# Cross-attention probabilities of a decoder layer: transposed by DMA in place of TensorE and ScalarE

## The diff under test

The eight TensorE transposes of a score tile, the PSUM bank that they write and the copy from that bank to PX by ScalarE are taken out. In their place one DMA on the queue of SyncE reads the tile of PEX (128 x 1024, bf16) and writes it transposed into PX. The scheduler is told 400 ns for its issue and 256 KB for its transfer; its other rules stay.

```diff
     def xattn(post, pump):
         bks = Banks(P, 2)
-        bkt = Banks(P)
         bko = Banks(P)
...
-                b = bkt.next()
-                bv = banks[b][:, :].bitcast(BF16)
-
-                def tr(e, bv=bv, pe_=pe_):
-                    ins = None
-                    for c in range(KC):
-                        ins = e.transpose(bv[:, c * 128:(c + 1) * 128], pe_.ap[:, c * 128:(c + 1) * 128], identb.ap)
-                    return ins
-                P.add("pe", tr, reads=pe_.hs + identb.hs, writes=[hbk[b]], cost=8 * 64)
                 px = PX.v((tb % 2) * KC * TB, KC, TB)
-                src = bv.rearrange("p (c t) -> p c t", c=KC)
-                act(px.ap[:, :, j * 128:(j + 1) * 128], src, AF.Copy, [hbk[b]], px.hs, D)
+                d = px.ap[:, :, j * 128:(j + 1) * 128]
+                P.add("sp", lambda e, d=d, pe_=pe_: e.dma_start_transpose(out=d, in_=pe_.ap), reads=pe_.hs, writes=px.hs,
+                      cost=400, dma=128 * 4 * MEM * 2)
```

## The program it belongs to

```python
hq = rmsnorm(x, xattn_norm[l])
m = rmsnorm(mem, mem_norm[l])
xq = (hq @ w_xq[l]).reshape(B, S, X_HEADS, X_HD)        # 4 heads of 256
xk = (m @ w_xk[l]).reshape(B, M, X_HEADS, X_HD)         # M = 256
xv = (m @ w_xv[l]).reshape(B, M, X_HEADS, X_HD)
sc = jnp.einsum('bshd,bmhd->bhsm', xq.astype(jnp.float32), xk.astype(jnp.float32)) * (X_HD ** -0.5)
p = jax.nn.softmax(sc, axis=-1)
xo = jnp.einsum('bhsm,bmhd->bshd', p, xv.astype(jnp.float32)).reshape(B, S, D).astype(x.dtype)
x = x + xo @ w_xo[l]
```

## Baseline

| | |
|---|---|
| time, median of 3 runs | 1715.28 us (1714.84 to 1716.5) |
| profiled execution | 1714.74 us; span of its slowest core 1713.2 us |
| busy over the span: PE, DVE, ACT, POOL | 1677.3 us (98%), 932.1 (54%), 697.3 (41%), 321.9 (19%) |
| chain that ended last | PE 93%, DVE 3%, DMA 3% |
| cross-attention, 1140 to 1260 us: PE, DVE, ACT busy | 120.0, 90.1, 67.4 us; granted clock 1.00; DMA share 0.14 |
| PE transposes of PEX (line 1686) | 128, the first at 1140.9 us, the last group from 1231.1 us |
| ACT copies bank to PX (line 774) | 16, median 1023 ns, 1147.0 to 1231.9 us |

### Profiler output for the unedited kernel

The page is one execution under the profiler, slowest core; times in us unless marked ns, Lnnn a source line. Parts: engine busy times, 40 slices in busy tenths (PEclk is TensorE's granted clock), DMA queues, the critical chain, the costliest instruction groups (busy, mean ns, idle before and its releaser), DMA issues.

```text
span 1713.2 us, 24239 instructions; the slowest of 8 cores (1709.5 to 1713.2 us)
## 1 busy us (share of the span) xinstructions
PE 1677.3 (98%) x8346; PEld 804.1 (47%) x8346; DVE 932.1 (54%) x1513; ACT 697.3 (41%) x1090; POOL 321.9 (19%) x341
## 2 busy tenths in 40 slices
PE   5999999999999999999999999999999999999997
PEld 3544445455444544444545444444444444444444
DVE  4677453233579766656676444587653222423456
ACT  4531111113247768676877633356440111011144
POOL 0111001011002554434444453100000000000000
PEclk9999999999999999999999999999999999999999
DMA  8934466155583222313201783820121221220022
GB/s 166 198 68 75 136 136 95 22 95 106 148 207 90 60 52 51 64 35 56 64 19 37 186 162 117 191 77 1 26 50 25 50 38 33 41 37 13 7 99 99
DMA packets 60726, 138.47 MB, mean 81 GB/s; under 512 B 5696, under 2 KB 28224, under 8 KB 55872
## 3 DMA queue, kind: packets, MB, share of 16 engines
q0 software_dynamic: 25344, 62.40, 23.1%
q1 hardware_dynamic: 35264, 74.53, 13.4%
HBM read 165.74 MB, written 33.55 MB: 116 GB/s over the span
## 4 chain that ended last, share of the span: by engine, by line
PE 93%; DVE 3%; DMA 3%; issue 1%; ACT 1%; DVEq 0%; SPq 0%; POOL 0%; ACTq 0%; POOLq 0%
PE bank L758 90%; DMA W<-f_w 1%; DMA rope<-RT 1%; DMA X<-x 1%; DVE XC L1315 0%; PE bank L1686 0%; PE bank L1482 0%; PE bank L1485 0%; DVE hT L995 0%; PE bank L1514 0%; DVE T L1393 0%; DVE X L995 0%; PE bank L1487 0%; PE bank L1504 0%; PE bank L1441 0%
## 5 line engine op out<-in xcount | busy, mean ns | idle before, releaser
L758 PE MATMUL bank<-hT,W 128*128 128x512 bf16 (+1 forms) x2912 | 618.9, 373 | 2.7 <-DVE hT L995 1.8
L758 PEld LDWEIGHTS bank<-hT,W 128*128 128x128 bf16 x2912 | 285.2, 98 | 325.5 <-issue 4.7
L774 ACT ACTIVATE STMP<-bank 128x512 f32<-128x512 f32 (+1 forms) x182 | 105.3, 582 | 538.0 <-PE bank L758 522.3
L758 PE MATMUL bank<-HID,W 128*128 128x512 bf16 (+1 forms) x1448 | 312.9, 373 | 1.4 <-DVE HID L1081 1.0
L1099 DVE SCALAR_TENSOR_TENSOR X<-bank,X 128x512 f32<-128x512 f32 (+1 forms) x264 | 176.9, 674 | 195.6 <-PE bank L758 194.9
L1081 DVE TENSOR_TENSOR HID<-bank,STMP 128x512 bf16<-128x512 f32 (+1 forms) x182 | 120.6, 671 | 248.6 <-PE bank L758 243.3
L758 PEld LDWEIGHTS bank<-HID,W 128*128 128x128 bf16 x1448 | 141.5, 98 | 161.9 <-issue 3.2
L788 POOL DMA_DIRECT2D W<-f_w x88 | 46.9, 546 | 743.5 <-PE bank L758 565.0
L774 ACT ACTIVATE SQN<-X 128x1024 bf16<-128x1024 f32 (+2 forms) x100 | 86.3, 883 | 135.4 <-DVE X L1099 57.1
L758 PE MATMUL bank<-hT,GW 128*128 128x512 bf16 x512 | 119.3, 379 | 2.1 <-DVE T L1393 2.1
L758 PE MATMUL bank<-hT,RW 128*128 128x512 bf16 x512 | 119.0, 379 | 0.2 <-DVE SC L1445 0.2
(11 more groups left out here) (164 smaller groups left out, 1796.5 us busy)
## 6 DMA issues: line engine op xcount, KB each, us to landing
W<-f_w POOLq DMA_DIRECT2D x44, 512.0 KB, 6.4
W<-f_w POOLq DMA_DIRECT2D x44, 256.0 KB, 8.9
park<-X SPq DMA_DIRECT2D x8, 1024.0 KB, 5.7
gate_scr<-GU SPq DMA_DIRECT2D x64, 128.0 KB, 1.9
GIN<-gate_scr SPq DMA_DIRECT2D x8, 1024.0 KB, 10.1
X<-park SPq DMA_DIRECT2D x8, 1024.0 KB, 11.9
X<-x SPq DMA_DIRECT2D x7, 1024.0 KB, 12.3
out<-X SPq DMA_DIRECT2D x12, 512.0 KB, 2.9
```

The lines of the kernel that those rows point to most:

```text
L758: ins = e.matmul(out_ap, l, r, start=(start and i == 0), stop=(stop and i == n - 1), skip_group_check=skip)
L774: P.add("act", lambda e: e.activation(out, in_, func, **kw), reads=reads, writes=writes, cost=act_cost(n, nap), tab=tab)
```

## A guess before measuring

TensorE sets the cross-attention's pace, but the added chain of DMA transposes was put on the path: 128 us needed where 86 us are there, 42 us more, less 7.2 us, gives 1750 us, range 1707 to 1825 us.

## Measured

New time over old: 0.9958, so close to no change.

With the DMA the kernel took 1709.14 us (median of 8 runs), the kernel before 1715.78 us beside it (median of 8); the ratio is 0.9958, 95% interval 0.9947 to 0.9969, so 0.42% or about 7.2 us faster. (Both medians count every run, also those with a lower granted clock on some cores, and so lie 6.6 us apart; the ratio leaves these runs out.) The profiled execution took 1707.91 us, its slowest core 1706.0 us. So the change came out on the side that the prediction had given 0.29, just inside the low end of the range.

What follows compares the result with a forecast made beforehand.

Steps and rivals of the forecast that it cites:

- this term: Cross-attention, TensorE: 16 groups of eight transposes removed, 0.45 us each to the next score matmul, give back about 7.2 us.
- ScalarE's copies bound nothing: Cross-attention, ScalarE: it loses 16 copies of 1.02 us, which were claimed to bound nothing.
- the price of one transpose by DMA: Filling PX: 1024 assumed 256 B pieces on 16 engines take 6.7 us, some 8 us with start and landing.
- the prediction's sum: Cross-attention: sixteen chained transposes need 128 us where 86 us are there; 42 us more, less 7.2 us, gives 1750 us.
- the way to the other side: Transposing DMA lands like a plain one, 3.6 us, hidden behind scores and projections: 1708 us; faster by over 0.2% had 0.29.
- 10.5 us for eight in a row: Filling PX: at the skill's 1309 ns per 128x128 bf16 block by DMA, the kernel would take about 1790 us.
- no transpose can begin before about 1147 us: Start of the cross-attention transposes: PX overlaps MG, so the earliest start stays as in the kernel before.
- 16 transposes, each waiting for the one before, must fit into the 86 us: Cross-attention: PX handles chain the transposes between 1146.98 and 1232.9 us; over 5.4 us each stretches the stage.

## Afterwards

### Why the prediction was wrong

The prediction was 1750 us, slower; the kernel took 1709.14 us beside 1715.78 us of the kernel before, ratio 0.9958 (0.9947 to 0.9969), so 0.42% faster.

**The main cause of the gain is the 7.1 us of TensorE that the transposes occupied.** TensorE has no idle time in the cross-attention (120.00 us busy in the profile before from 1140 to 1260 us), and 16 groups of eight transposes held it 0.45 us each. With these groups put back as work that nobody reads, while the DMA still did the transposing, the kernel took 1715.5 us, ratio to the kernel before 1.0000 (0.9991 to 1.0009): the whole gain was gone. The prediction had this term right, 7.2 us.

**That ScalarE's copies bound nothing was right.** With 16 copies of 1.06 us put back on ScalarE, and no transposes on TensorE, the kernel took 1708.46 us, ratio 0.9958 (0.9945 to 0.9971). Nor does the new order of the operations carry the gain: both of these kernels run in new orders of their own, the one without TensorE's transposes keeps the gain and the one with them loses it.

**The step that failed is the price of one transpose by DMA: "some 8 us with the start and the landing". It took 3.1 us.** The prediction reckoned 1024 pieces of 256 bytes, on 16 DMA engines, at the time that the packets of the hardware queue took in the kernel before. The count of pieces was nearly right: 1056 packets of 249 bytes a transpose. The price of a piece was not: 0.104 us was read off packets of 2.1 KB and carried over to packets an eighth as long, which took 0.021 us. So 66 packets on each engine took 1.4 us where 6.7 us were reckoned. A price per packet taken from one size was not a price for another.

A plain DMA of the same 256 KB was the nearer comparison. In the profile before, such DMAs on the same queue landed in 2.2 us (out<-X) and 3.6 us (CS<-rope), which the prediction quotes, and in 6.3 us (rope<-RT), which it leaves out:

```profile
rope<-RT SPq DMA_DIRECT2D x8, 256.0 KB, 6.3
```

The 3.1 us lie among these. But the three lie on both sides of the (86 + 7.2) / 16 = 5.8 us at which the prediction's sum turns from faster to slower (the 86 us are explained below), so they did not settle the side beforehand either. The prediction had the fast landing as the way to the other side, with 1708 us, and gave faster only 0.29. The Trainium skill ("Advanced Engine Details and Errata", X-Bar Transpose (TRN2)) states that transposing DMAs are as fast as regular ones; the trace agrees, 3.1 us beside 2.2, 4.2 and 6.1 us of plain 256 KB DMAs on the same queue in the same execution. The Trainium skill ("VectorE: DVE Perf Modes", The three transpose paths) gives 1309 ns for a 128x128 block by DMA, from which 10.5 us for eight in a row is an estimate; the trace does not bear it out as a price per block, since all eight landed in 3.1 us.

**Two more steps did not hold.** The first is that no transpose can begin before about 1147 us, because the transposed tiles (PX) share space with MG, which the mixers' output projection reads until then. They do share it, but that time came from the order of the kernel before. With a DMA in place of the copy the scheduler put the whole projection ahead (why was not tested), and the first transpose began at 1132.55 us. The second is that 16 transposes, each waiting for the one before, must fit into the 86 us over which ScalarE's 16 copies were spread, 5.4 us each, so that each 1 us over 5.4 us costs 16 us. With each tile transposed twice (6.3 us a tile) this gives 101 us, 15 more, less 7: 1723 us; the kernel took 1716.12 us, level with the kernel before (1.0001, 0.9991 to 1.0011). With three (9.4 us a tile) it gives 150 us, 64 more, less 7: 1772 us; the kernel took 1732.16 us, ratio 1.0094 (1.0078 to 1.0111). With two, TensorE waited only at the start (5.1 us up to the first block's projection), and the later blocks hid their 25 us of transposes in 28 us of products. With three, the chains of neighbouring blocks ran side by side, 48 transposes in 125 us. So the gain is used up at about 6.3 us a tile, in the order that the scheduler chose there, and the sum's slope beyond was too steep by far: it asks 49 us from two to three, and 16 us were measured.

Even with these two steps wrong, 3.1 us would have given the right side: below the 5.4 us, the prediction's own sum leaves 7.2 us of gain. What was mis-sized decided it.

### What to carry to other kernels

Where one engine is busy without a gap, work moved from it to a DMA queue was worth just what it occupied here (start to the next instruction's start, 0.45 us for eight transposes whose records are 0.22 us each), since the products around it covered the landing. Price a new DMA by all the plain ones of the same bytes on its queue (here 2.2 to 6.3 us) before building it up from packets of another size; where they lie on both sides of the price at which the sum turns, say so and measure one. To know how much slack a hidden transfer has, do it twice and three times in a chain: here the second, in the order that it brought with it, used the gain up, and the trace showed that it was at the first block, where nothing is left to overlap. A scheduler that reorders around the longer chain changes what is compared, so look at the order of each kernel too.

### What was not expected of the hardware

The packets of a transpose, 249 bytes on average, took 0.021 us of a DMA engine each, a fifth of the 0.104 us of the hardware queue's packets of 2.1 KB in the whole profile before; its issue held SyncE's queue 1.23 us.

Behind a wait of a few microseconds the granted clock fell, on some cores only. With each tile transposed twice, core 0 was idle 2.44 us ahead of the first projection, and core 4 2.33 us. Stretches of the two, core 0 first (us, TensorE busy, granted clock, DMA share, GB/s):

```profile
1170.00:1172.00 2.00, 1.96 (x7) 0.68 0.54 103
1172.00:1174.00 2.00, 2.00 (x6) 0.50 0.60 116
```

```profile
1165.00:1170.00 5.00, 3.87 (x18) 1.00 0.51 100
1170.00:1172.00 2.00, 2.00 (x11) 1.00 0.19 36
1172.00:1174.00 2.00, 2.00 (x11) 1.00 0.68 131
```

Core 0's projection began at 1170.05 us; it ran at 0.50, the lower level of 1.2 GHz, for some 3 us behind the wait and did about half the matmuls (6 where core 4 did 11). Core 4's projection had begun at 1166.13 us, and its stretch behind the wait shows the full clock. The first projection took 15.66 us on four of the eight cores (0, 3, 5, 7) and 13.97 us on the others, after waits of 2.2 to 2.4 us on all of them. The four that fell are those whose projection began last, from 1168.46 us on; why the clock fell there and not on the others was not settled.
